# Which engine copies the second four heads inside a triangular solve

## The diff under test

In levels 1 to 5 ScalarE copies only heads 0 to 3 of the product and the turned inverse. VectorE copies heads 4 to 7; its copy stands in its program ahead of the add of the first half of the same level. The one semaphore for the copies becomes two, one for each half. Sizes, data types and the matmuls stay.

```diff
--- before.py
+++ after.py
@@ -416,7 +416,7 @@
         av_ready = sem("av_ready")
         aoff_ready = sem("aoff_ready")
         q_psum = sem("q_psum")
-        q_ready = sem("q_ready")
+        q_ready = [sem(f"q{hf}_ready") for hf in range(2)]
         t_psum = sem("t_psum")
         t_ready = sem("t_ready")
         gT_psum = sem("gT_psum")
@@ -1110,18 +1110,16 @@
                     act.wait_ge(av_psum, 2 * l + t + 1)
                     nc.scalar.activation(AV, PS[:, 0, :], ACT.Copy).then_inc(av_ready, 1)
                     for lev in range(1, 6):
-                        for hf in range(2):
-                            act.wait_ge(q_psum, 24 * l + 12 * t + 2 * lev + hf + 1)
-
-                            if lev > 1:
-                                act.wait_ge(t_psum, 20 * l + 10 * t + 2 * (lev - 2) + hf + 1)
-                            nc.scalar.activation(QT[:, 4 * hf:4 * hf + 4].rearrange("p (b h) m n -> p b (h m n)", b=2),
-                                                 PS[:, 2 + 2 * hf:4 + 2 * hf, 0:4 * CHUNK], ACT.Copy).then_inc(q_ready, 1)
-                            if t == 1 and hf == 1 and 1 < lev < 5:
-                                split_mix(30 + lev, 512)
-                            if t == 0 and hf == 1 and lev == 1:
-                                act.wait_ge(ret_oc, l + 1)
-                                nc.scalar.activation(sq, xn[:, :, RW:2 * RW], ACT.Square).then_inc(ret_sq, 1)
+                        act.wait_ge(q_psum, 24 * l + 12 * t + 2 * lev + 1)
+
+                        if lev > 1:
+                            act.wait_ge(t_psum, 20 * l + 10 * t + 2 * (lev - 2) + 1)
+                        nc.scalar.activation(QT[:, 0:4].rearrange("p (b h) m n -> p b (h m n)", b=2), PS[:, 2:4, 0:4 * CHUNK], ACT.Copy).then_inc(q_ready[0], 1)
+                        if t == 1 and 1 < lev < 5:
+                            split_mix(30 + lev, 512)
+                        if t == 0 and lev == 1:
+                            act.wait_ge(ret_oc, l + 1)
+                            nc.scalar.activation(sq, xn[:, :, RW:2 * RW], ACT.Square).then_inc(ret_sq, 1)
                     act.wait_ge(gT_psum, 2 * l + t + 1)
                     nc.scalar.activation(tl[:, 3, t].rearrange("p (q c n) -> p c q n", q=4, c=2),
                                          PS[:, 0:2, 0:4 * CHUNK].rearrange("p c (q n) -> p c q n", q=4), ACT.Copy).then_inc(gT_ready, 1)
@@ -1628,6 +1626,11 @@
                                 TTop(TM[:, 4 * hf:4 * hf + 4].rearrange("p (b h) n -> p b h n", b=2), got.rearrange("p b (h n) -> p b h n", h=2),
                                      idb.rearrange("p (b h) n -> p b h n", b=2), ALU.add).then_inc(t_ready, 1)
                                 continue
+                            if hf == 0:
+                                dve.wait_ge(q_psum, 24 * l + 12 * t + 2 * lev + 2)
+                                if lev > 1:
+                                    dve.wait_ge(t_psum, 20 * l + 10 * t + 2 * (lev - 2) + 2)
+                                nc.vector.tensor_copy(QT[:, 4:8].rearrange("p (b h) m n -> p b (h m n)", b=2), PS[:, 4:6, 0:4 * CHUNK]).then_inc(q_ready[1], 1)
                             dve.wait_ge(t_psum, 20 * l + 10 * t + 2 * (lev - 1) + hf + 1)
 
                             dve.wait_ge(t_ready, base - 1)
@@ -2663,7 +2666,7 @@
                         if lev == 0:
                             continue
                         for hf in range(2):
-                            pe.wait_ge(q_ready, 20 * l + 10 * t + 2 * (lev - 1) + hf + 1)
+                            pe.wait_ge(q_ready[hf], 10 * l + 5 * t + lev)
                             for h in (4 * hf, 4 * hf + 2, 4 * hf + 1, 4 * hf + 3):
                                 for c, rows in enumerate(CHUNKS):
                                     at = CHUNKS[1 - c if crossed(h) else c]
```

## The computation

```python
def step(state, inp):                      # rwkv7_scan
    r_t, w_t, k_t, v_t, a_t, b_t = inp
    sa = jnp.einsum('bhvk,bhk->bhv', state, a_t)
    state = (state * w_t[:, :, None, :] + sa[..., None] * b_t[:, :, None, :]
             + v_t[..., None] * k_t[:, :, None, :])
    return state, jnp.einsum('bhvk,bhk->bhv', state, r_t)
...
y_rwkv = rwkv7_group(proj[..., :RWKV_IN], ...)
y_ret = retnet_group(proj[..., RWKV_IN:])
x = x + jnp.concatenate([y_rwkv, y_ret], axis=-1) @ w_out[l]
x = x + 0.5 * swiglu(rms_norm(x, ffn2_norm[l]), ...)
```

## Baseline

| what | value |
| --- | --- |
| measured, median of 3 runs | 2272.83 us (2270.24 to 2274.76) |
| profiled execution: its own time | 2270.64 us |
| profiled execution: span | 2268.8 us |
| granted TensorE clock, mean | 0.994 |
| TensorE matmul busy | 2197.9 us (97%) |
| VectorE busy | 1428.7 us (63%) |
| ScalarE busy | 1011.3 us (45%) |
| GpSimd busy | 71.8 us (3%) |
| copies to `QT`, L1118, 128x512 | 40, median 597 ns, from 307.1 to 920.8 us |
| ScalarE idle before them until TensorE L2661 | 20.3 us, 25 times |
| adds to `TM`, L1635, 128x256 | 32, median 421 ns |

### One profiled run, no edit

The page is one execution under the profiler, slowest core; times in us unless marked ns, Lnnn a source line. Parts: engine busy times, 40 slices in busy tenths (PEclk is TensorE's granted clock), DMA queues, the critical chain, the costliest instruction groups (busy, mean ns, idle before and its releaser), DMA issues.

```text
span 2268.8 us, 36211 instructions
## 1 busy us (share of the span) xinstructions
PE 2197.9 (97%) x13881; PEld 1697.2 (75%) x13881; DVE 1428.7 (63%) x2029; ACT 1011.3 (45%) x1395; POOL 71.8 (3%) x82
## 2 busy tenths in 40 slices
PE   8999999999999999999999999999999999999997
PEld 6888977888888897788877687865555686765654
DVE  6776766777777676677755466784322556884223
ACT  6665534554544553354442343574222333673221
POOL 0000021000000001200000000000000000000000
PEclk9999999999999999999999999999999999999999
DMA  8776603566677561366664434599996441799993
GB/s 233 210 194 178 188 29 110 167 184 183 204 205 203 176 181 49 94 168 186 193 190 153 134 121 133 199 330 384 368 338 242 141 156 38 250 332 397 357 341 140
DMA packets 350099, 458.10 MB, mean 202 GB/s; under 512 B 18542, under 2 KB 224018, under 8 KB 349842
## 3 DMA queue, kind: packets, MB, share of 16 engines
q1 hardware_dynamic: 344960, 446.35, 61.2%
q10 hardware_dynamic: 5010, 9.98, 1.4%
HBM read 451.56 MB, written 1.05 MB: 199 GB/s over the span
## 4 chain that ended last, share of the span: by engine, by line
PE 84%; DVE 8%; issue 3%; ACT 3%; DMA 1%; POOL 0%; SPq 0%; ACTq 0%; DVEq 0%; POOLq 0%
PE PS L2186 14%; PE PS L2187 7%; PE PS L2420 5%; PE PS L2497 4%; PE PS L2499 4%; PE PS L2498 4%; PE PS L2205 4%; PE PS L2204 4%; PE PS L2206 4%; PE PS L2424 3%; PE PS L2377 2%; PE PS L2378 2%; PE PS L2379 2%; PE PS L2315 2%; PE PS L2317 2%
## 5 line engine op out<-in xcount | busy, mean ns | idle before, releaser
L2186 PE MATMUL PS<-xT,whi 128*128 128x512 f32 x1408 | 502.6, 399 | 4.3 <-DVE wlo L1358 2.3
L2187 PE MATMUL PS<-xT,wlo 128*128 128x256 f32 x1408 | 395.2, 281 | 0.0
L1358 DVE TENSOR_TENSOR wlo<-raw,whi 128x1024 fp32r<-128x1024 f32 x264 | 322.2, 1223 | 70.4 <-ACT whi L874 65.5
L874 ACT ACTIVATE whi<-raw 128x1024 fp32r<-128x1024 f32 x264 | 277.8, 1055 | 128.6 <-PE PS L2206 116.9
L1982 DVE TENSOR_TENSOR wlo<-raw,whi 128x1024 fp32r<-128x1024 f32 x148 | 178.1, 1222 | 238.5 <-ACT whi L925 238.0
L2186 PEld LDWEIGHTS PS<-xT,whi 128*128 128x128 f32 x1408 | 264.7, 188 | 71.8 <-DVE wlo L1358 4.7
L2187 PEld LDWEIGHTS PS<-xT,wlo 128*128 128x128 f32 x1408 | 266.1, 189 | 3.2
L925 ACT ACTIVATE whi<-raw 128x1024 fp32r<-128x1024 f32 x148 | 153.6, 1055 | 230.0 <-PE PS L2379 143.2
L2497 PE MATMUL PS<-whi,xT 128*128 128x416 f32 (+2 forms) x480 | 180.8, 377 | 7.4 <-DVE wlo L1351 3.3
L2499 PE MATMUL PS<-whi,xT 128*128 128x416 f32 (+2 forms) x480 | 177.5, 370 | 0.0
L2498 PE MATMUL PS<-wlo,xT 128*128 128x416 f32 (+2 forms) x480 | 176.6, 368 | 0.0
(11 more groups left out here) (523 smaller groups left out, 3973.8 us busy)
## 6 DMA issues: line engine op xcount, KB each, us to landing
raw<-in_ffn_w_gate_dram SPq DMA_DIRECT2D x88, 512.0 KB, 5.4
raw<-in_ffn_w_up_dram SPq DMA_DIRECT2D x88, 512.0 KB, 6.4
raw<-in_ffn_w_down_dram SPq DMA_DIRECT2D x88, 512.0 KB, 3.8
raw<-in_l_e_up_dram SPq DMA_DIRECT2D x64, 512.0 KB, 6.5
raw<-in_l_e_gate_dram SPq DMA_DIRECT2D x64, 512.0 KB, 6.4
ring<-in_l_e_up_dram SPq DMA_DIRECT2D x64, 512.0 KB, 7.1
raw<-in_l_e_down_dram SPq DMA_DIRECT2D x64, 512.0 KB, 5.4
ring<-in_l_e_gate_dram SPq DMA_DIRECT2D x64, 512.0 KB, 6.3
```

What stands on the lines that cost most here:

```text
L874: nc.scalar.activation(whi[:, m if slot is None else slot], raw[:, m, j], ACT.Copy).then_inc(hi_done[m], 1)
L1358: nc.vector.tensor_tensor(wlo[:, w], raw[:, m, j], whi[:, w].bitcast(F32), ALU.subtract).then_inc(lo_done[m], 1)
L2186: mm(both, whi[:, m, ks], xT2[:, :, k, :], start=(k == 0), stop=False, skip_group_check=True)
L2187: last = mm(first, wlo[:, m, ks], xTh[:, k, :], start=False, stop=(k == KB - 1), skip_group_check=True)
```

## Measured

New time over old: 1.0017, so close to no change.

| what | before | after |
| --- | --- | --- |
| measured, median of 20 runs | 2272.52 us | 2276.02 us (2272.88 to 2279.78) |
| ratio after to before | | 1.0017, 95% interval 1.0010 to 1.0024 |
| profiled execution: its own time | 2270.64 us | 2273.85 us |
| profiled execution: span | 2268.8 us | 2272.1 us |
| VectorE busy | 1428.7 us | 1440.8 us |

The changed kernel is slower by 0.17%: 3.5 us by the medians, 3.9 by the ratio. The lines of the new kernel are L1117 (ScalarE's copy), L1633 (VectorE's copy), L1638 (the add) and L2676 (the correction matmuls).

A forecast was written before the change was run, and what follows sets the result against it. The prediction took the level-to-level chain of the triangular solves as the bound: 2.2 us lost in each layer's first tile and 1.5 in its second, 7.4 us over two layers, giving 2280 us, range 2274.5 to 2286.

The forecast's parts named there:

- held add: Solve levels: VectorE's copy, set ahead of the first half's add, makes the next product about 0.25 to 0.3 us later.
- The split frees nothing: Copy pair in each solve level: ScalarE's second copy is hardly held by its first, so two engines free almost nothing.
- Side work beside the solve: Three levels of each layer's first tile: VectorE's other work plus the copy delays the add, 0.55 us each (0.69 less slack).
- the second half's correction moves only by 0.1 us: Solve levels: the second half's correction matmuls, at 308.52 in the profile before, start only 0.1 us later.
- The second tile: Second tile's solve in each layer: shorter side work, five levels at 0.3 us, 1.5 us lost per layer.
- Nothing absorbs it: After the solves: all later work waits for them, so the whole 7.4 us loss over two layers stays.
- a loss of more than 0.2%: Whole kernel: the outcome case slower by over 0.2%, given chance 0.75.
- within 0.2%: Whole kernel: the outcome case of a time within 0.2% of before, given chance 0.20.

## Review

### Why the forecast held in direction and range and was too large

**The main cause.** The changed kernel is slower, 2276.02 against 2272.52 us, ratio 1.0017, mainly because each of 20 solve levels now has a VectorE copy on its chain: 3.0 of the 3.3 us between the two profiled spans lie in the four solves. VectorE is also the engine that adds the first half's correction and that runs side work between levels. TensorE also stops by itself at times, inside a group of matmuls that waits for nothing. Without these gaps the four solves went from 50.7 to 55.4 us. Two parts were told apart. With both copies still on ScalarE and an unused copy of the same size put at the same place on VectorE, the add was held exactly as in the changed kernel (2.66 us and not 2.50 in level 1), and the solves took 52.3 us without gaps: the held add is 1.6 of the 4.7 us. The changed kernel differs from that one in where the second half is really copied, and this is the other 3.1 us. Its sign in the trace is that TensorE, in levels 1 to 4, waited 8.4 us for VectorE's copies, where it had waited 4.7 us for ScalarE's. With a VectorE copy of half the size the add was not held, level 1 was back at 2.50 us and the solves without gaps at 50.0.

How much of the measured 3.5 us this explains is less sure than that it is there. The sums come from one profiled execution of each kernel. The kernel with the half-size copy took 2276.38 us, ratio 1.0016, as long as the changed one, with 9.5 us of gaps; with one TensorE wait less it took 2275.16 us, ratio 1.0006 (0.9997 to 1.0016). The kernel with the unused copy took 2275.45 us, ratio 1.0007 (0.9998 to 1.0017); this interval reaches from no change to the loss of the changed kernel. What sets the length of the gaps stays open, and so does the part that they have in the medians.

**The split frees nothing: right.** The forecast was that ScalarE's second copy had hardly been held by its first. It started 0.74 us after it before, and VectorE's copy starts 0.75 us after it now.

**The held add, 0.25 to 0.3 us in a plain level: right in kind, too large.** It is 0.16 us in level 1 of all four solves. The forecast set the copy's whole record, 0.69 us, ahead of the add. But the engine takes the next instruction 0.61 us after the copy's start (306.36 to 306.97), and the same distance stood in the trace of before, where one copy of this form followed another from 332.22 to 332.83:

```profile
332.22 0.69 DVE L1609 COPY raw<-PS 128x512 f32<-128x512 f32 x1
332.83 0.68 DVE L1610 COPY raw<-PS 128x512 f32<-128x512 f32 x1
```

With 0.61 the sum gives 307.87 + 0.61 - 308.31 = 0.17 us. The Trainium skill says in Perfetto Trace Analysis, under "DVE / Act Engine Instruction", that a VectorE record ends when the write is acknowledged, while the next instruction may begin its reads somewhat earlier; the 0.69 and 0.61 agree with that. The forecast also charged this hold to every plain level anew. With the unused copy the first solve's level 2 took 2.50 us, what a plain level takes without it. The hold alone was paid once, in level 1, and came again where side work, or a second half that is late too, made the add late anew.

**Side work beside the solve, 0.55 us in three levels of each first tile: right in kind, somewhat large, and in part for another reason.** Level 3 lost 0.42 and 0.46 us, level 4 lost 0.31 and 0.33, level 5 of the first solve 0.53. With the side work cut to a few columns in both kernels the change costs 3.7 us and not 4.7. The forecast laid all of this on the held add and said that the second half's correction moves only by 0.1 us. That is so in a plain level and wrong beside side work: in level 3 the correction started 2.19 us after the first half's products ended and not 1.57. With the unused copy instead, level 3 still takes 3.30 us, but levels 4 and 5 are back at 2.56 and 2.45 us, apart from a gap. So in those two the late second half is the cost, which no term of the forecast had.

**The second tile, 1.5 us in each layer: too large.** Without gaps the two second tiles lost 1.0 and 0.7 us. Their side work is short: in level 3 of the first layer the copy began 0.79 us after the first products, where VectorE was all but free (0.81 us in level 1, where it was free).

**Nothing absorbs it: not shown.** The sum without gaps is 4.7 us against 7.4 forecast. The profiled solves differ by 3.0 us, as the execution of the changed kernel has 2.1 us of gaps and that of before 3.8. Whether the slower pace gives TensorE's instructions time, or the two executions only differ by chance, is open. The ratio of 20 runs each puts the whole at 3.9 us. The forecast time of 2280 us was thus 4 us too high, its range of 2274.5 to 2286 held the result near its lower end, by its width and not by the sum, and the 0.75 given to a loss of more than 0.2% went to the wrong side of the line: the loss of 0.17% fell to the case "within 0.2%", which had 0.20.

### What to carry to other kernels

Before a copy is moved to the "other" engine, see whether the first engine's queue or the producer ends its wait: if the second copy starts when its matmuls end, two engines are not faster than one. Then look at what the receiving engine does next on the same chain, and at what it was doing when the input came; a short gap in its rows may already be spoken for. To size such a hold take the distance between the starts of two instructions in a row, not the length of the record.

### What was not expected of the hardware

TensorE's gaps in the solves, where they come, come at the same instructions in all kernels with the same TensorE program. The first such place in the first solve is behind the 25th matmul of level 2's second half. This is how it reads in the timeline of the kernel before with side work cut, and of the changed one with side work cut (the brackets count from the modelled end of a matmul, so the distance between starts is larger):

```profile
310.64 0.28 PE L2661 MATMUL PS<-tab,solve_a 64*64 64x64 f32 x4 [0.28 <-issue]
```

```profile
311.34 0.28 PE L2664 MATMUL PS<-tab,solve_a 64*64 64x64 f32 x4 [0.51 <-issue]
```

The distances between matmuls at that place were 0.35 to 1.00 us in seven of the eight kernels. Two places that follow one another lie 127 matmuls apart, each with its weight load, so with the waits some 256 instructions. Added instructions move the places. With one TensorE wait more in each level, the place in level 5 of the first solve, behind 4 added waits, comes 2 matmuls and their 2 weight loads earlier. In the second solve a place behind 8 added waits comes 4 matmuls earlier, in the third one behind 14 comes 7, and in the fourth one behind 18 comes 9. Both kernels with the added wait have the new places, and the kernel in which the half-size copy does with one wait has the old ones again. So the count of instructions sets the place.

The same trace has a queue that carries instructions, in packets of 16 KB (1.43 MB in 87); line of the queues of the kernel before:

```profile
q8 instruction: 87, 1.43, 0.3%
```

All 55 gaps over 0.2 us inside groups, in the eight traces, ended 2.2 to 2.9 us after the start of the last of these packets. The Trainium skill says in Runtime: NRT & Kernel Launch, under "Instruction fetch mechanics", that instructions come in 16 KiB blocks of 256 and that crossing from one to the next is mostly hidden. The size and the spacing agree with the trace. If the gaps are these crossings, they are not all hidden where the matmuls are 64x64: the gaps sum to 2 to 9.5 us over four solves of 54 to 60 us. The moved places bear out that gaps come every so many instructions. That a late packet makes the gap is argued from place and time and not shown, and what sets a gap's length stays open.
